# A vector-matrix product of a fused two-block kernel, moved from split matmuls on TensorE to multiply-adds on VectorE

**Profile.** The page is one execution under the profiler, slowest core; times in us unless marked ns, Lnnn a source line. Parts: engine busy times, 40 slices in busy tenths (PEclk is TensorE's granted clock), DMA queues, the critical chain, the costliest instruction groups (busy, mean ns, idle before and its releaser), DMA issues.

```text
span 2144.8 us, 26886 instructions
## 1 busy us (share of the span) xinstructions
PE 2011.3 (94%) x9771; PEld 1622.0 (76%) x9771; DVE 1561.3 (73%) x1706; ACT 1307.8 (61%) x1548; POOL 25.4 (1%) x20
## 2 busy tenths in 40 slices
PE   5999999989989999899799999999999999999997
PEld 2766689977778887687587887878878787787875
DVE  6566578746655544565698988989879898798985
ACT  5366366536554444464576776767767676676764
POOL 1000000000000000000000000000000000000000
PEclk8999999999999999899799999999999999999998
DMA  9366545544345555343398997989889898898992
GB/s 340 116 240 251 178 156 177 196 138 138 137 157 178 195 177 176 110 146 118 109 374 323 359 364 284 375 324 346 331 307 370 325 356 321 313 372 304 352 336 108
DMA packets 249926, 535.12 MB, mean 249 GB/s; under 512 B 8306, under 2 KB 44146, under 8 KB 249632
## 3 DMA queue, kind: packets, MB, share of 16 engines
q1 hardware_dynamic: 248368, 528.91, 69.4%
q0 software_dynamic: 720, 2.88, 0.4%
q10 hardware_dynamic: 672, 1.25, 0.2%
HBM read 531.93 MB, written 1.06 MB: 249 GB/s over the span
## 4 chain that ended last, share of the span: by engine, by line
PE 74%; DVE 12%; ACT 5%; issue 4%; DMA 4%; ACTq 0%; SPq 0%; DVEq 0%
PE main L486 66%; DVE wlo L1535 6%; PE X L486 4%; DMA raw<-in_moe_w 3%; PE Y L486 2%; ACT whi L1189 2%; ACT xn L1220 1%; PE Y L985 1%; DMA raw<-in_ada_w 1%; DVE al L1526 1%; DVE work L1926 1%; PE X L985 0%; DMA raw<-in_w_out 0%; DVE work L1809 0%; DVE work L1821 0%
## 5 line engine op out<-in xcount | busy, mean ns | idle before, releaser
L1535 DVE TENSOR_TENSOR wlo<-raw,whi 128x1024 fp32r<-128x1024 f32 x994 | 1178.3, 1232 | 285.0 <-ACT whi L1189 279.0
L1189 ACT ACTIVATE whi<-raw 128x1024 fp32r<-128x1024 f32 x994 | 995.5, 1053 | 446.1 <-PE main L486 347.3
L486 PE MATMUL main<-whi,al 128*128 128x512 f32 x1504 | 603.3, 401 | 31.9 <-DVE al L1827 7.0
L486 PE MATMUL main<-wlo,ah 128*128 128x512 f32 x1504 | 593.3, 394 | 0.0
L486 PE MATMUL main<-whi,ah 128*128 128x512 f32 x1504 | 593.0, 394 | 0.0
L486 PEld LDWEIGHTS main<-whi,al 128*128 128x128 f32 x1504 | 287.2, 191 | 96.9 <-issue 37.4
L486 PEld LDWEIGHTS main<-whi,ah 128*128 128x128 f32 x1504 | 287.2, 191 | 61.7
L486 PEld LDWEIGHTS main<-wlo,ah 128*128 128x128 f32 x1504 | 287.9, 191 | 57.7
L486 PE MATMUL main<-whi,gl 128*128 128x512 f32 x560 | 223.5, 399 | 12.4 <-DVE wlo L1535 12.4
L486 PE MATMUL main<-whi,gh 128*128 128x512 f32 x560 | 221.2, 395 | 0.0
L486 PE MATMUL main<-wlo,gh 128*128 128x512 f32 x560 | 221.2, 395 | 0.0
(11 more groups left out here) (253 smaller groups left out, 1443.6 us busy)
## 6 DMA issues: line engine op xcount, KB each, us to landing
raw<-in_moe_w SPq DMA_DIRECT2D x338, 1024.0 KB, 6.2
raw<-in_dense_w SPq DMA_DIRECT2D x42, 1024.0 KB, 5.0
raw<-in_w_in SPq DMA_DIRECT2D x40, 1024.0 KB, 5.5
raw<-in_ada_w SPq DMA_DIRECT2D x24, 1024.0 KB, 6.5
raw<-in_w_up SPq DMA_DIRECT2D x22, 1024.0 KB, 5.1
raw<-in_w_down SPq DMA_DIRECT2D x11, 1024.0 KB, 5.0
raw<-in_w_o SPq DMA_DIRECT2D x8, 1024.0 KB, 5.5
raw<-in_ple_gate_w SPq DMA_DIRECT2D x8, 1024.0 KB, 5.6
```

The costliest lines, as they stand in the source:

```text
L486: ins = nc.tensor.matmul(out, lhsT, rhs, start=start, stop=stop)
L1189: fn(whi[:, s, half], raw[:, r, half], ACT.Copy).then_inc(sem, 1)
L1535: last = V.tensor_tensor(wlo[:, s, half], raw[:, r, half], whi[:, s, half].bitcast(F32), ALU.subtract)
```

**Old kernel.**

| | us |
|---|---|
| median of 3 runs (lowest, highest) | 2146.93 (2144.89, 2150.22) |
| span of the profiled execution | 2144.8 |
| TensorE matmuls busy | 2011.3 (94%) |
| VectorE busy | 1561.3 (73%) |
| ScalarE busy | 1307.8 (61%) |
| chain that ended last: TensorE, VectorE, ScalarE, DMA | 74%, 12%, 5%, 4% |

**Computes.**

```python
c_act = jax.nn.silu(c)
mod = c_act @ ada_w[l] + ada_b[l]                      # (1, 6144)
shift1, scale1, gate1, shift2, scale2, gate2 = jnp.split(mod, 6, axis=-1)
h = rms_norm(x, norm1_g[l]) * (1 + scale1) + shift1
z = h @ w_in[l]                                        # q, k, v, p, g_attn, g_pool
... # attention with 8 heads, pooling over windows
merged = (sigmoid(g_attn) * (attn @ w_branch_attn[l])
          + sigmoid(g_pool) * (pool @ w_branch_pool[l]))
x = x + gate1 * (merged @ w_out[l])
h2 = rms_norm(x, norm2_g[l]) * (1 + scale2) + shift2
x = x + gate2 * (conv_ffn(h2))
... # second block: two layers, the last one with 8 experts
```

**Patch.** A unit of the modulation's matrix is now 256 whole rows of one column block, so each partition gets two pieces of 4 KB from it instead of four of 2 KB. VectorE multiplies the raw weights by the activated vector, one number for each partition, and accumulates eight such terms in a 128 x 1024 tile `mod_part`. The sum over partitions is left to `mod_turn`, with `mod_part` as the stationary operand and a column of ones. The units are no longer rounded or split. VectorE works through all modulation units that stand ahead of a unit that it is about to split (`gemv_to` in `split_to`), and through the last block after the attention's last output. The raw buffers are freed by VectorE's step counter.

```diff
--- before.py
+++ after.py
@@ -141,7 +141,7 @@
 def weight_stream():
 
     def ada(pc):
-        return [("ada", 2 * pc + n, kh) for n in range(2) for kh in range(2)]
+        return [("ada", pc, t) for t in range(4)]
 
     u = ada(0) + ada(1)
     u += [("in", n, kh) for n in range(4) for kh in range(2)] + [("poolw",)]
@@ -197,7 +197,6 @@
         modc = sb("modc", [P, 48])
         acol = sb("acol", [P, 2, KD])
         cact = sb("cact", [P, KD])
-        cparts = sb("cparts", [P, KD, 2], F32R)
         router = sb("router", [P, KD, EXPERTS])
         rparts = sb("rparts", [P, KD, 2 * EXPERTS], F32R)
         rh, rl = rparts[:, :, 0:EXPERTS], rparts[:, :, EXPERTS:2 * EXPERTS]
@@ -233,7 +232,7 @@
         gate_row = wk(12800, D)
         gate_a = wk(15872, TT, D)
 
-        mod_rows = [wk(16896 if pc == 1 else 17920, D)[0:2] for pc in range(6)]
+        mod_part = [wk({1: 16896, 3: 0, 5: 0}.get(pc, 17920), D) for pc in range(6)]
         pp = wk(ARENA - TT * D, TT, D)
 
         vrow = wk(0, NVT, P)
@@ -349,7 +348,7 @@
         turn_hi = sem("turn_hi")
         turn_his = Signal(turn_hi, HI_STEPS)
         small_set = sem("small_set")
-        cact_hi, cact_lo = sem("cact_hi"), sem("cact_lo")
+        cact_ready, gemv_step = sem("cact_ready"), sem("gemv_step")
         acol_ready = signal("acol_ready", [(0,), (1,)])
         std_ready = signal("std_ready", [(m, tt) for m in NORMS for tt in range(TT)])
         xn_ready = signal("xn_ready", [(m, tt) for m in NORMS for tt in range(TT)])
@@ -415,9 +414,9 @@
 
         units = weight_stream()
         at_unit = {u: n for n, u in enumerate(units)}
-        split_no, direct_no = {}, {}
+        split_no, direct_no, ada_no = {}, {}, {}
         for u in units:
-            own = direct_no if u[0] in DIRECT else split_no
+            own = direct_no if u[0] in DIRECT else ada_no if u[0] == "ada" else split_no
             own[u] = len(own)
         split_at = [at_unit[u] for u in split_no]
         NU, NS = len(units), len(split_no)
@@ -436,7 +435,7 @@
         def source(u):
             k = u[0]
             if k == "ada":
-                return kn(a["ada_w"][0], u[2], u[1])
+                return a["ada_w"][0][u[2] * 256:(u[2] + 1) * 256, u[1] * D:(u[1] + 1) * D].rearrange("(k p) n -> p k n", p=P)
             if k == "in":
                 return kn(a["w_in"][0], u[2], u[1])
             if k == "poolw":
@@ -561,27 +560,12 @@
                                k == 0, k == KD - 1)
                 return last
 
-            def gemv(pc):
-
-                for n in range(2):
-                    o = bank_open(pe, ("modrow", pc, n))
-                    for kh in range(2):
-                        w = unit(("ada", 2 * pc + n, kh), 4, 512)
-                        for k in range(4):
-                            kk = 4 * kh + k
-                            mm(o[0:2, :], cparts[:, kk, :], w[1][:, k, :], kk == 0, False)
-                            last = mm(o[0:2, :], cparts[:, kk, :], w[0][:, k, :], False, kk == KD - 1)
-                        if kh == 1:
-                            bank_full(last, ("modrow", pc, n))
-                        free_units()
-
             def mod_turn(pc):
 
                 o = bank_open(pe, ("mod", pc))
+                pe.wait_ge(gemv_step, 16 * (pc + 1))
                 for c in range(KD):
-                    if c % 4 == 0:
-                        moved(pe, "modrow", pc, c // 4)
-                    last = mm(o[:, c:c + 1], mod_rows[pc][:, c * P:(c + 1) * P], ones[0:2, 0:1], start=True, stop=True)
+                    last = mm(o[:, c:c + 1], mod_part[pc][:, c * P:(c + 1) * P], ones[:, 0:1], start=True, stop=True)
                 bank_full(last, ("mod", pc))
 
             def gate_rows(g):
@@ -708,13 +692,12 @@
                 last = tr(o[:, t * P:(t + 1) * P], vrow[:, t, :], ident)
             bank_full(last, ("vec",))
             where[("vec",)][2] = 0
-            pe.wait_ge(cact_lo, 1)
-            gemv(0)
             pe.wait_ge(loaded["rel"], 32)
             o = bank_open(pe, ("relv",))
             bank_full(mm(o[0:HEADS, :], relw[0:BUCKETS + 1, :], relsel[0:BUCKETS + 1, :], start=True, stop=True), ("relv",))
-            gemv(1)
+            where[("relv",)][2] = 0
             norm_turn(0)
+            where[("norm", 0, 0)][2] = where[("norm", 0, 1)][2] = 2
             mod_turn(0)
             mod_turn(1)
 
@@ -761,7 +744,6 @@
                 project(("in", 4 + j), ("gate", j))
                 if j:
                     mod_turn(1 + j)
-                gemv(2 + j)
                 prob_turn(j)
                 if j < PAIRS - 1:
                     scores(0, j + 1)
@@ -1080,6 +1062,8 @@
                     old = units[n - RAW]
                     if old in split_no:
                         sp.wait_ge(lo_ready, split_no[old] + 1)
+                    elif old in ada_no:
+                        sp.wait_ge(gemv_step, 4 * (ada_no[old] + 1))
                     else:
                         sp.wait_ge(direct_used, direct_no[old] + 1)
                 src = source(u)
@@ -1259,13 +1243,10 @@
             act.dma_start(vrow, a["vector_rows"].rearrange("(t p) n -> p t n", p=P)).then_inc(loaded["vrow"], 16)
             act.dma_start(h[:, :, :], a["x"][0].rearrange("(t p) d -> p t d", p=P)).then_inc(loaded["x"], 16)
             moved(act, "vec")
-            then(fn(cact[:, :], cols("c", 0, KD), ACT.Silu))
-            fn(cparts[:, :, 0], cact[:, :], ACT.Copy).then_inc(cact_hi, 1)
+            fn(cact[:, :], cols("c", 0, KD), ACT.Silu).then_inc(cact_ready, 1)
+            rms_std(0)
             split_to(2)
-            rms_std(0)
-            keep_ahead(act, ("modrow", 0, 1))
             moved(act, "mod", 0)
-            keep_ahead(act, ("mod", 1))
             act.wait_ge(*acol_ready.after(0))
             norm_out(0)
             act.wait_ge(loaded["router"], 16)
@@ -1535,12 +1516,43 @@
                     last = V.tensor_tensor(wlo[:, s, half], raw[:, r, half], whi[:, s, half].bitcast(F32), ALU.subtract)
                 last.then_inc(done, 1)
 
-            split = [0]
+            split, summed = [0], [0]
+            ada_at = [at_unit[u] for u in ada_no]
+
+            def gemv_unit(m):
+
+                pc, t = divmod(m, 4)
+                at, acc = ada_at[m], mod_part[pc]
+                dve.wait_ge(raw_loaded[at % RAW], 16 * (at // RAW + 1))
+                if t == 0:
+                    if pc == 3:
+                        moved(dve, "poolF", 1)
+                    if pc > 3:
+                        b, n, _ = where[("mod", pc - 2)]
+                        dve.wait_ge(filled[b], n)
+                for k in range(2):
+                    for half in range(2):
+                        step, cut = 4 * m + 2 * k + half, slice(half * 512, (half + 1) * 512)
+                        w, c = raw[:, at % RAW, k * D:(k + 1) * D][:, cut], cact[:, 2 * t + k:2 * t + k + 1]
+                        if t + k == 0:
+                            last = V.tensor_scalar(acc[:, cut], w, c, None, ALU.mult)
+                        else:
+                            dve.wait_ge(gemv_step, step - 1)
+                            last = V.scalar_tensor_tensor(out=acc[:, cut], in0=w, scalar=c, in1=acc[:, cut],
+                                                          op0=ALU.mult, op1=ALU.add)
+                        last.then_inc(gemv_step, 1)
+
+            def gemv_to(n):
+
+                for m in range(summed[0], n):
+                    gemv_unit(m)
+                summed[0] = max(summed[0], n)
 
             def split_to(n):
 
                 for s in range(split[0], n):
                     at = split_at[s]
+                    gemv_to(sum(1 for x in ada_at if x < at))
                     rest_of_unit(s % HALF, at % RAW, hi_ready, 2 * s, lo_ready)
                 split[0] = max(split[0], n)
 
@@ -1552,11 +1564,6 @@
                 dve.wait_ge(*turn_his.after(*key[:2], step))
                 return V.tensor_tensor(lo, o[:, (step % 2) * 512:(step % 2 + 1) * 512].rearrange("p (c t) -> p c t", t=S),
                                        hi.bitcast(F32), ALU.subtract)
-
-            def modulation_rows(pc):
-                for n in range(2):
-                    o = result(dve, ("modrow", pc, n))
-                    read_out(V.tensor_copy(mod_rows[pc][:, n * 512:(n + 1) * 512], o[0:2, :]), ("modrow", pc, n))
 
             def modulation(pc):
                 o = result(dve, ("mod", pc))
@@ -1609,15 +1616,14 @@
             V.memset(relw[BUCKETS:BUCKETS + 1, :], 1.0).then_inc(small_set, 1)
             o = result(dve, ("vec",))
             read_out(V.tensor_copy(vec[:, :], o[:, 0:NVT * P]), ("vec",))
-            dve.wait_ge(cact_hi, 1)
-            V.tensor_tensor(cparts[:, :, 1], cact[:, :], cparts[:, :, 0].bitcast(F32), ALU.subtract).then_inc(cact_lo, 1)
-            split_to(2)
-            moved(dve, "vec")
-            modulation_rows(0)
+            dve.wait_ge(cact_ready, 1)
+            gemv_to(2)
```

(6 more changed lines are left out.)

**Outcome.** The kernel needs nearly the same time, 0.21% less.

The changed kernel takes 2141.41 us (median of 13 runs, 2137.68 to 2144.47), the kernel before 2144.89 us in 13 runs beside it (2141.59 to 2150.22). The ratio is 0.9979, with a 95% interval of 0.9971 to 0.9988: 4.5 us or 0.21% faster, within 0.3%. The prediction's likeliest case and its time, 2144 us, hold; its steps fare less well.

A forecast was written before the change was run, and what follows sets the result against it. It took VectorE, not relieved, to pace the start and the rounds, with only TensorE's unchanged work counting after 209 us. 2146.9 - 3.5 (start) + 1.5 (rounds and last block) gave about 2145, put at 2144 for 4 KB rows; range 2134 to 2153.

The forecast's parts named there:

- likeliest case: Whole kernel: time within 0.3% of the kernel before, chance 0.53; faster by more had 0.32, slower 0.15.
- The kernel moves little, most likely within 0.3%: Whole kernel: TensorE and ScalarE are relieved, VectorE is not; about 2144 us, within 0.3% at chance 0.53.
- A multiply-add costs 0.65 us: VectorE's new sums: each 128x512 multiply-add estimated at 0.65 us, so 2.6 us a unit against 2.3 for a split.
- The norm output comes at 43.5 us, and 3.5 us are left of that gain behind a colder TensorE: Start: ScalarE's norm output begins near 43.5 us instead of 48.2; after 1 us back for TensorE's clock, gain 3.5 us.
- 4 KB rows may load a little sooner: Loads of the matrix: longer rows might arrive slightly earlier, taking the forecast from about 2145 to 2144 us.
- A colder TensorE costs 1 us: Start: a TensorE idle before may meet a lower clock, 0.73 at 50 to 60 us, giving 1 us back.
- A round takes 22.5 us: Four rounds, 114 to 209 us: some 22.5 us each against 23.6, in two rounds, so 2 us gained.
- The late last block costs 3 to 4 us: End of rounds: last column block summed after the last attention output, 10.4 us with TensorE waiting; 3 to 4 us lost.
- strongest way to slower: Sums cost 0.75 us each, the last leave TensorE idle 12 us, its clock falling for the branch projections; 2154 us.

**Why the total was right and its steps were not.**

The kernel became 4.5 us (0.21%) faster, though TensorE lost 41.9 us of busy time and ScalarE 48.6. **The main cause: the matmuls and splits that went lay in the rounds of attention. Before, a round was a loop through TensorE, ScalarE and VectorE; now the middle two run at VectorE's pace, 20.0 us instead of 23.6, and 8.3 us of the 10.6 gained by the fourth round are given back at once, because VectorE sums the last column block only after the last attention output, with TensorE waiting.** With those sums alone moved up, to where VectorE was idle, the first branch matmul started at 199.1 instead of 209.7 us and the kernel took 2131.1 instead of 2141.4 us.

That the total came out was in part luck. Up to the first probabilities 3.5 us were to be gained and 1.3 were; from there to the end of the branches 1.5 were to be lost and 1.0 was gained. Together that is 2.0 us forecast and 2.3 measured, from steps that missed on both sides. The rest of the measured 4.5 us arises later, where the code is the same and the lead of the profiled execution moves between 1.1 and 7 us; its cause stays open.

- **"The kernel moves little, most likely within 0.3%": right.** It was said because VectorE is not relieved. Its busy time is 1560.5 us against 1561.3: sums of about 2.5 us a unit (10.1 us for the four of a block) replaced splits of 2.3 and the row copies.
- **"A multiply-add costs 0.65 us": nearly.** One takes 0.742 us by itself, but 14 in a row took 9.36 us, 0.67 each, since the next starts before the last has ended. The estimate came from a two-input 128x512 operation of 0.69 us. For that operation the Trainium skill (VectorE: DVE Perf Modes, the section on the TRN2 errata) has (N+151)/0.96 ns, 691 ns at N = 512; the trace agrees, with 0.69. The first term of each block has one tensor input and took 0.478 us. The perf-mode tier table of the same page of the Trainium skill has 2x for a float32 `tensor_scalar` in SBUF and 1x for `tensor_tensor`; the trace agrees in direction, with 0.478 us for the one-tensor product against 0.742 for the multiply-add.
- **"The norm output comes at 43.5 us, and 3.5 us are left of that gain behind a colder TensorE": wrong.** It came at 44.85 us, 3.4 us earlier than before instead of 4.7, and 1.3 us were left at the first probabilities. The forecast had VectorE's sums and two splits set the norm output. It started eight sums at 14.5 us, as the landing of the first unit; but that is the second unit's landing, VectorE took up the first at 9.3 us, and so the sum was one unit, 2.6 us, too long. The sums end at 34.9 us, and VectorE then waits 4.55 us for the input projection's weights. This is the step that failed: the loads were taken as given. In the changed order VectorE copies the relative bias after two units, at 17.0 us, and no longer behind the first block's rows, at 32.1 us; GpSimd waits for this copy, and so it asked for 2.2 MB of rows and constants at 23 to 24 us instead of 39 to 40, in a stretch that loads at 389 to 403 GB/s without a pause. They went ahead of the weights that were waited for. With these two loads held back until those weights had landed, and nothing else changed, the norm output began at 40.3 instead of 44.9 us and the kernel took 2135.2 us. There the chain was the forecast one, with next to no wait (0.47 us) on VectorE: 43.5 us less the unit too many is 40.9.
- **"4 KB rows may load a little sooner": not where it counts.** With the sums on VectorE but 2 KB pieces, the kernel took 2141.0 us (against 2141.4) and the norm output came 1.5 us later. With 4 KB rows and the product still split on TensorE it took 2144.5 us, where the kernel before took 2144.0 beside it. The engine, not the row, made the difference. The rows did load a little faster, 383 against 364 GB/s from 10 to 20 us.
- **"A colder TensorE costs 1 us": mis-sized, 2.0 us in the profiled execution, and mostly in another place.** The query projection's first 36 matmuls took 10.40 us against 10.12. But from 80 to 90 us the granted clock was 0.67 against 0.83, and the stretch from the turn of the queries at 83 us to the next transposes at 96.5 us took 13.7 us against 11.9. That is most of the 2.0 us lost between the norm output and the first probabilities. In the run with the last sums moved up, whose code is the same up to there, the granted clock of that stretch was 0.83 again and it took 12.3 us. There 1.0 us was lost up to the first probabilities instead of 2.0, and 0.1 us in the run with half of the sums left out of the rounds, so this loss is not a firm property of the change. The clock cost 3.2 us more in a place where the sum had not counted it, behind the last block's sums (see the last point).
- **"A round takes 22.5 us": wrong, 20.0 us.** The terms were oversized: 10.1 us of sums (forecast 10.4), 4.6 of splits (4.7), some 3.7 of attention work (4.1), 1.6 of waiting for the exponentials (2.5), and no handshake (1), because splits, sums and attention follow one another without a gap. Nor did only two rounds gain: from the first to the fourth probabilities 2.1, 3.6 and 3.6 us were won. The first of these is held by loads as well, with VectorE waiting 2.1 us for the modulation's weights. That VectorE is what holds the other two is shown by leaving half of the sums out: a round fell from 20.0 to 18.4 us. That it fell by 1.6 and not by 5 shows that other limits are right behind: the loads, and in one of the two rounds TensorE, busy for 18.3 of 18.4 us. Which of them binds was not tested.
- **"The late last block costs 3 to 4 us": right in mechanism, mis-sized: 8.3 us.** TensorE waited 8.7 us for these sums, its granted clock was then 0.50 from 204 to 212 us, and the sum over partitions and the branches took 3.2 us longer for it; with the sums moved up both ran at a clock of 1.00 and these 3.2 us were gone. The Trainium skill (TensorE: Matmul & The Clock Gate, the section on what's actually happening) says that throttled is the default state and activity releases it; the trace agrees here, where the clock fell to 0.50 within the wait and returned to 1.00 by 213 us, behind TensorE's work from 206 us on. A long wait is not the only way down: with the sums moved up the clock was 0.50 from 194 to 196 us after a wait of 0.90 us. The forecast compared with a last round that was itself set too long, and left the clock out. This error and that of the start were against the kernel, that of the rounds was for it, and the three nearly cancelled: the lead over the kernel before was 1.3 us at the first probabilities, 10.6 at the fourth and 2.3 at the end of the branches.

The forecast's strongest way to slower was sums of 0.75 us each and an idle of 12 us on TensorE, with a falling clock. A sum costs 0.67 and TensorE waited 8.7 us. The clock did fall, which cost 3.2 us, but the shorter rounds more than paid for it.

**What to carry to other kernels.**

Taking work off the busiest engine is worth what the slowest link of its stage allows: count each engine per round, and the loads, and then look at what the first round and the last do differently. Work moved to another engine needs a place in that engine's order as well; here the same 10 us of sums cost 9 to 10 us more or less depending on whether they stood before or behind a wait for the old engine. And when a stretch loads at full rate, ask what the change lets other queues issue earlier, since a load that nobody needs yet can push back the one that is waited for.

**What the runs showed of the hardware beyond that.**

- One core loaded 394 GB/s over 25 us. The view of the DMA from 20 to 45 us in the kernel after:

```profile
DMA packets 3395, 9.86 MB, mean 394 GB/s; under 512 B 168, under 2 KB 168, under 8 KB 3267
```

  The Trainium skill (DMA: Bandwidth & Descriptors, Specifications) has an HBM limit of about 358 GB/s for each of two cores, half of 716. No run here has the other core at work; with this one core alone the rate was higher.
- A load takes longer beside others: the same 1 MB unit of the input projection took 11.35 us beside the constants' loads and 6.90 us without them.
- Pieces of 2 KB loaded some 5% slower than pieces of 4 KB. From 10 to 20 us, with the modulation's units on the way, five kernels with 4 KB pieces read 383 or 384 GB/s, and the two with 2 KB pieces 364.
- TensorE's granted clock varied between executions of the same code: from 80 to 90 us it was 0.67 in the kernel after, and 0.83 in the run with the last sums moved up.
